# Gate and up product: a plain first chunk, another order, quarter loads, and two weight sums by adding transfers

## The edit

- Chunk 0 is computed with the eight plain products (near tokens first), so it needs no activation sums; the far products use negated activations, whose sign is taken back in the silu's scale and in the product.
- The last transposes of the out stage are interleaved with its last products and with chunk 0. No engine waits for the others at the two rendezvous around the up stage; they only report there.
- The seven products of chunks 1 to 10 run in another order, with four banks.
- Each chunk from 1 on is loaded as four 512 KB quarters plus one more copy of the upper gate quarter; s3 and s1 are made by two transfers of GpSimd's queue that add the upper up quarter and the lower up quarter to what lies there. VectorE makes s2 and s4.
- The first two units of the down product are split during the last chunk; the first down unit takes token tiles 2, 3, 0, 1.

```diff
+        def hat_turned_pe(pe, i, passed_by=None):
+            pe.wait_ge(S("ffn_hat"), i + 1)
+            for k in range(KD):
+                last = nc.tensor.transpose(ps[:, 2 * i + k // 4, (k % 4) * P:(k % 4 + 1) * P], xf_hat[:, i, k * P:(k + 1) * P], ident[:, :])
+                if k == 0 and passed_by:
+                    last.then_inc(S(passed_by), 1)
...
         def out_pe(pe):
...
             turned(2)
+            hat_turned_pe(pe, 0)
             product(2)
-            hat_turned(0)
             turned(3)
-            pe.drain().then_inc(S("chunk_free"), 1)
-            product(3)
-            for j in range(2):
-                pe.drain().then_inc(S("chunk_free"), 1)
-            for i in range(1, LT):
-                if i == LT - 1:
-                    pe.wait_ge(S("ffn_turn_free"), 2)
-                    keep_clock(0, 12)
-                hat_turned(i)
-            keep_clock(0, 22)
+            hat_turned_pe(pe, 1, "chunk_free")
+            product(3, 0)
+            hat_turned_pe(pe, 2)
+            product(3, 1)
...
-        UP_ORDER = ("b11", "t2", "b21", "t1", "t3", "b22", "t4")
-        UP_BANK = (0, 1, 0, 2, 1, 2, 1)
+        UP_ORDER = (("a11", "b11", 0), ("s1", "t1", 1), ("a22", "t4", 3), ("s2", "t2", 2), ("a12", "b21", 0), ("s4", "b22", 1), ("s3", "t3", 2))
...
         def up_sp(sp):
             for u in range(UP):
                 n, at = N_GU + u, slice(256 * u, 256 * (u + 1))
-                sp.wait_ge(S("chunk_free"), n + (3 if u else 1))
-                bring(sp, n, [(up_slot(ring, u)[:, :, 256 * h:256 * (h + 1)], t[w][0][:, at].rearrange("(k p) n -> p k n", p=P))
-                              for h, w in enumerate(("w_gate", "w_up"))])
+                if u < 2:
+                    sp.wait_ge(S("chunk_free"), (21, 24)[u])
+                if u:
+                    if u >= 3:
+                        sp.wait_ge(S("up_product"), up_done(u - 2, "s3"))
+                    sp.dma_start(up_weights(ring, u, "s3"), t["w_gate"][0][0:HB, at].rearrange("(k p) n -> p k n", p=P)).then_inc(S(f"up_base{u % 2}"), 16)
+                for c in range(2):
+                    for r, w in enumerate(("w_gate", "w_up")):
+                        if u >= 2 and c == 0 and r == 0:
+                            sp.wait_ge(S("up_product"), 7 if u == 2 else up_done(u - 2, "s1"))
+                        if u >= 2 and c == 1:
+                            sp.wait_ge(S("up_product"), 8 if u == 2 else up_done(u - 2, ("a12", "a22")[r]))
+                        sp.dma_start(up_quarter(ring, u, r, c), t[w][0][HB * c:HB * (c + 1), at].rearrange("(k p) n -> p k n", p=P)).then_inc(
+                            S(f"chunk_in{n % SLOTS}") if c else S(f"up_in{u % 2}"), 16)
+
+        def up_pool(pool):
+            for u in range(1, UP):
+                at = slice(256 * u, 256 * (u + 1))
+                for name, c in (("s3", 0), ("s1", 1)):
+                    if name == "s3":
+                        pool.wait_ge(S(f"up_base{u % 2}"), 16 * ((u + 1) // 2))
+                    else:
+                        up_front(pool, u)
+                    pool.dma_start(up_weights(ring, u, name), t["w_up"][0][HB * c:HB * (c + 1), at].rearrange("(k p) n -> p k n", p=P),
+                                   accum_op=ALU.add).then_inc(S(f"up_added{u % 2}"), 16)
+
+        def up_summed(eng, u):
+            eng.wait_ge(S(f"up_added{u % 2}"), 32 * ((u + 1) // 2))
+
+        def up_front(eng, u):
+            eng.wait_ge(S(f"up_in{u % 2}"), 32 * (u // 2 + 1))
...
+        def up_s2(dve, u):
+            if u >= 2:
+                dve.wait_ge(S("up_product"), up_done(u - 1, "s2"))
+            up_summed(dve, u)
+            up_front(dve, u)
+            up_sum(up_weights(ring, u, "s2"), up_quarter(ring, u, 1, 0), up_quarter(ring, u, 0, 0))
...
+        def up_plain_pe(pe):
+            near = (("a11", "b11", 0), ("a12", "b21", 0), ("a21", "b11", 1), ("a22", "b21", 1))
+            far = (("a21", "b12", 3), ("a22", "b22", 3), ("a11", "b12", 2), ("a12", "b22", 2))
+            for n, (w, x, b) in enumerate(near + far):
+                if n == 3:
+                    hat_turned_pe(pe, 3)
...
+                up_product_pe(ps[:, b, :], up_his(g), up_weights(ring_r, 0, w), (up_parts if n < 4 else up_far)[x], n % 2 == 0, 2 if n == 0 else 0)
...
         def up_act(act):
...
+                if u == UP - 1 and w == "a12":
+                    act.wait_ge(S("up_product"), up_done(u, "s2"))
+                    down_hi(act, 0)
+                if u == UP - 1 and w == "s4":
+                    act.wait_ge(S("up_product"), up_done(u, "a12"))
+                    down_hi(act, 1)
...
         def up_dve(dve):
...
+                if w == "a12":
...
+                    if more:
+                        up_s2(dve, u + 1)
...
+                if w == "s3":
...
+                        up_s4(dve, u + 1)
...
         def down_sp(sp):
             for j in range(UP):
                 n = N_DN + j
-                sp.wait_ge(S("chunk_free"), n + (3, 3, 2, 1)[min(j, 3)])
+                if j < 4:
+                    sp.wait_ge(S("up_product"), up_done(UP - 2, "s1") if j == 0 else up_done(UP - 1, ("s1", "s4", "s3")[j - 1]))
+                else:
+                    sp.wait_ge(S("chunk_free"), n + 1)
...
             out_pe(pe)
-            rendezvous(pe, "pe")
+            arrive(pe, "pe")
             up_pe(pe)
-            rendezvous(pe, "pe")
             down_pe(pe)
```

More of the change, by code:

```diff
@@ L363, in build @@
         hT_lo = [hT_r[:, k, 0:LAT] for k in range(KD)]
-        hid_hi = A_r(13312, 2, LAT)
+        hid_hi = [A_r(at + LAT * f, LAT) for at in (18432, 13312) for f in range(2)]
         hid_lo = A_r(2048, FT, LAT)
@@ L1216, in out_sp @@
                 load(sp, N_OUT + j, 0, wsplit(N_OUT + j, t["w_out"][0][:, j * HB:(j + 1) * HB], HB))
+        def hat_turned_pe(pe, i, passed_by=None):
[4 more added lines that the diff above has]
+                    last.then_inc(S(passed_by), 1)
+                if k % 4 == 3:
+                    last.then_inc(S("ffn_turn_acc"), 1)
         def out_pe(pe):
@@ L1225, in turned, with product @@
                         last.then_inc(S("o_turn_acc"), 1)
-            def product(i):
+            def product(i, *only):
                 pe.wait_ge(S("o_turn_free"), 2 * i + 2)
-                for j in range(2):
+                for j in only or range(2):
                     if i == 0:
@@ L1232, in product @@
                     mm(ps[:, 2 * i + j, :], [(hT[:, k, tok_of(i)], slot(N_OUT + j)[:, k, :]) for k in range(KD)]).then_inc(S("mix_acc"), 1)
[L1234 to L1239, removed]
             pe.sem_inc(S("unit_used"), 2)
@@ L1285, in out_act, with modulated_tile @@
         def out_act(act):
-            def modulated_tile(i):
-                for k in range(KD):
+            def modulated_tile(i, nk=KD):
+                for k in range(nk):
                     if k % 4 == 0:
@@ L1300, in out_act @@
                     post_square(act, i, j)
+                    if i == 3 and j == 0:
+                        modulated_tile(2)
+                        for g in (2, 3):
+                            up_hi(act, g)
                 post_root(act, "mix", i)
+                if i == 2:
+                    modulated_tile(1)
                 act.wait_ge(S("mix_x"), i + 1)
@@ L1308, in out_act @@
                         up_hi(act, g)
[L1309 to L1314, removed]
+                if i == 1:
+                    modulated_tile(0)
+            modulated_tile(3, 4)
         def out_dve(dve):
@@ L1345, in out_dve @@
-            for g in (2, 3):
-                up_lo(dve, g)
-            up_sums_dve(dve, 0)
+            post_tile(dve, "mix", y_out, 0, 0)
+            hat(0)
+            post_tile(dve, "mix", y_out, 0, 1)
+            hat(1)
+            for g in (0, 1):
+                up_lo(dve, g)
+            parts(0)
+            post_tile(dve, "mix", y_out, 0, 2)
+            hat(2)
+            parts(1)
+            dve.wait_ge(S("ffn_turn_free"), 6)
+            up_minus(dve, 0, "b12")
+            up_t3_sum(dve, 0)
@@ new lines, in out_dve @@
+            up_lo(dve, 2)
+            post_tile(dve, "mix", y_out, 0, 3)
+            up_lo(dve, 3)
+            hat(3)
+            up_minus(dve, 0, "b22")
+            for k in range(4, KD):
+                if k == 4:
+                    dve.wait_ge(S("ffn_turn_acc"), 2 * 3 + 2)
+                V.tensor_scalar(hT[:, k, tok_of(3)], ps[:, 7, (k - 4) * P:(k - 3) * P], cols[:, 32 + k:33 + k], cols[:, 24 + k:25 + k], ALU.mult, ALU.add)
+            dve.drain()
+            dve.wait_ge(S("ffn_turn_free"), 7)
@@ L1350, in build @@
+            up_minus(dve, 1, "b12")
+            up_t3_sum(dve, 1)
+            up_minus(dve, 1, "b22")
         N_GU, N_DN = 20, 31
         UP = FF // 256
-        UP_ORDER = ("b11", "t2", "b21", "t1", "t3", "b22", "t4")
-        UP_BANK = (0, 1, 0, 2, 1, 2, 1)
```

(266 more changed lines are left out.)

144 lines of the change are left out of this document (39 added, 105 removed).

## What the kernel has to compute

```python
def swiglu(h, w_gate, w_up, w_down):
    return (jax.nn.silu(h @ w_gate) * (h @ w_up)) @ w_down

x_lat = x_lat + m_lat[2][:, None] * rms_norm(y_lat, norm_mix_post[layer])
f_lat = swiglu(modulate(rms_norm(x_lat, norm_ffn_pre[layer]), m_lat[3], m_lat[4]),
               w_gate[layer], w_up[layer], w_down[layer])
x_lat = x_lat + m_lat[5][:, None] * rms_norm(f_lat, norm_ffn_post[layer])
```

## Baseline

| | before |
|---|---|
| median of 3 runs | 2723.96 us (2723.17 to 2732.25) |
| profiled execution: time, span | 2725.71 us, 2723.9 us |
| granted TensorE clock, mean | 0.971 |
| TensorE matmuls busy | 2539.3 us, 93% |
| VectorE busy | 1723.5 us, 63% |
| ScalarE busy | 1316.0 us, 48% |
| GpSimd busy | 185.0 us, 7% |
| DMA moved | 392.57 MB |

### One profiled run, no edit

How to read it: one execution, slowest core, us unless ns; L and a number is a source line. 1 busy time by engine, 2 the same in 40 slices (tenths; PEclk the granted TensorE clock), 3 DMA queues, 4 the chain that set the end, 5 groups by cost and what they waited for, 6 DMA issues and landing times.

```text
span 2723.9 us, 33139 instructions
## 1 busy us (share of the span) xinstructions
PE 2539.3 (93%) x12264; PEld 1898.9 (70%) x12264; DVE 1723.5 (63%) x2459; ACT 1316.0 (48%) x1885; POOL 185.0 (7%) x201
## 2 busy tenths in 40 slices
PE   6799888899999899899999999989989999999997
PEld 2587666499978577578876666646757887766664
DVE  6635576578843458544456888954854345688895
ACT  5423434444432443543234788725354333288883
POOL 0000000000000001000001222200100000122220
PEclk9899899999999999999998999999999999899999
DMA  9511100032223212022134999852202122399993
GB/s 343 187 62 63 36 1 1 31 94 94 93 97 108 95 63 92 1 95 91 62 113 159 367 353 356 306 205 74 82 32 93 62 93 80 142 317 367 365 356 134
DMA packets 198234, 392.57 MB, mean 144 GB/s; under 512 B 24127, under 2 KB 54863, under 8 KB 198095
## 3 DMA queue, kind: packets, MB, share of 16 engines
q1 hardware_dynamic: 170912, 340.55, 35.7%
q10 hardware_dynamic: 14831, 33.38, 3.3%
q0 software_dynamic: 12352, 16.81, 2.0%
HBM read 386.48 MB, written 29.36 MB: 153 GB/s over the span
## 4 chain that ended last, share of the span: by engine, by line
PE 65%; DVE 11%; DMA 4%; ACT 3%; issue 2%; DVEq 2%; ACTq 1%; SPq 0%; PEld 0%; POOLq 0%; PEldq 0%
PE banks L206 44%; PE banks L176 8%; DMA ring<-in_w_up 3%; PE banks L1495 3%; PE banks L3241 2%; DVE ring_parts L1435 1%; PE banks L182 1%; DVE ring_parts L3467 1%; DMA ring<-in_w_exp_up 1%; DVE ring L1393 1%; DVE arena L2413 1%; DVEq L2414 1%; DVE ring_parts L3473 1%; PE banks L2235 1%; PE banks L2886 1%
## 5 line engine op out<-in xcount | busy, mean ns | idle before, releaser
L206 PE MATMUL banks<-ring_parts,arena_parts 128*80 128x512 f32 (+2 forms) x1296 | 514.6, 397 | 0.0
L206 PE MATMUL banks<-hT_parts,arena_parts 128*128 128x512 f32 (+1 forms) x1248 | 447.8, 399 | 24.4 <-DVE ring_parts L236 8.7
L206 PE MATMUL banks<-arena_parts 128*128 128x512 f32 (+3 forms) x1280 | 410.9, 392 | 15.7 <-DVEq L167 9.9
L206 PE MATMUL banks<-hT_parts 128*128 128x512 f32 (+1 forms) x1024 | 405.2, 396 | 0.0
L206 PE MATMUL banks<-arena_parts,hT_parts 128*128 128x512 f32 (+1 forms) x1056 | 386.3, 395 | 5.5 <-DVEq L167 5.0
L3467 DVE TENSOR_TENSOR ring_parts<-ring,hT_parts 128x2048 fp32r<-128x2048 f32 x128 | 292.9, 2289 | 45.6 <-ACT hT_parts L3364 44.8
L206 PE MATMUL banks<-arena_parts,ring_parts 128*128 128x512 f32 (+1 forms) x816 | 315.8, 387 | 0.0
L206 PEld LDWEIGHTS banks<-hT_parts,arena_parts 128*128 128x128 f32 (+1 forms) x1248 | 217.3, 174 | 101.0 <-issue 13.5
L206 PEld LDWEIGHTS banks<-arena_parts 128*128 128x128 f32 (+2 forms) x1280 | 224.2, 175 | 87.5 <-DVEq L167 10.1
L206 PEld LDWEIGHTS banks<-ring_parts,arena_parts 128*80 128x80 f32 (+1 forms) x1296 | 216.2, 167 | 75.6 <-issue 0.7
L3364 ACT ACTIVATE hT_parts<-ring 128x2048 fp32r<-128x2048 f32 x124 | 237.0, 1911 | 30.8 <-DMA ring<-in_w_exp_up 17.8
(11 more groups left out here) (534 smaller groups left out, 3917.9 us busy)
## 6 DMA issues: line engine op xcount, KB each, us to landing
ring<-in_w_exp_gate SPq DMA_DIRECT2D x64, 1024.0 KB, 8.2
ring<-in_w_exp_up SPq DMA_DIRECT2D x64, 1024.0 KB, 10.7
ring<-in_w_exp_down SPq DMA_DIRECT2D x128, 512.0 KB, 5.0
ring<-in_w_in SPq DMA_DIRECT2D x58, 1024.0 KB, 7.2
ring<-in_w_mod SPq DMA_DIRECT2D x24, 1024.0 KB, 13.7
ring<-in_w_gate SPq DMA_DIRECT2D x11, 1024.0 KB, 5.4
ring<-in_w_up SPq DMA_DIRECT2D x11, 1024.0 KB, 7.9
ring<-in_w_down SPq DMA_DIRECT2D x22, 512.0 KB, 4.3
```

What stands on the lines that cost most here:

```text
L206: last = nc.tensor.matmul(out, l, r, start=start and i == 0, stop=stop and i == len(products) - 1)
```

## On the chip

New time over old: 0.9937, so faster.

| | before | after |
|---|---|---|
| median of 5 runs | 2726.26 us | 2709.3 us (2706.49 to 2713.24) |
| span of the profiled execution | 2723.9 us | 2710.4 us |
| TensorE matmuls busy | 2539.3 us | 2533.1 us |
| VectorE busy | 1723.5 us | 1689.9 us |
| GpSimd busy | 185.0 us | 213.6 us |

The ratio of the times is 0.9937, with a 95% interval of 0.9919 to 0.9955: 17.0 us faster.

What follows compares the result with a forecast made beforehand. The prediction took the gate and up product to be bound by TensorE. Gains of 17 us (start), 6 us (middle) and 5 us (end) summed to 28 us, giving 2696 us, range 2682 to 2732 us.

Steps and rivals of the forecast that it cites:

- The start: From the output projection's last product to the end of the first gate and up chunk: ends near 544 us, 17 us gained.
- The part on the plain chunk: Chunk 0 with plain products: tokens ready before 517.6 us, 23.0 us of products plus about 3 us of transposes.
- The middle: Chunks 1 to 9: earlier loads and two sums off VectorE bring 20.9 us per chunk to about 20.2, 6 us gained.
- The end: Gap between last gate and up product and down product, 5.9 us idle: splitting two units during the last chunk gains 5 us.
- The way to the other side: Strongest case against: additions of 9 us each cost every chunk some 4 us, 40 us in all, time about 2736 us.
- the lower price: Adding transfers in each chunk: two additions of 5 us, partly behind 10 us of loads, give 13 to 17 us.

## Review

### Why the prediction's range held and its parts missed

The forecast was 28 us faster, 2696 us, with 2682 to 2732 us as the range. The kernel became 17.0 us faster, 2709.3 us. The direction and the range held; the central value was 13 us too low. 11 us of that are gain that did not come, nearly all of it at one step, and 2 us are that the kernel before measured 2726.3 us in the later runs and not 2724.

**The main cause of the outcome.** The kernel is faster because TensorE lost three kinds of time in this stage, and each was cut: the empty stretch before the first product (by the plain first chunk, 4.7 us), small waits in every chunk (by the new order of the products and the fourth bank, 6.3 us), and the seam to the down product (6.0 us). It is not faster by more because the first cut was mostly given back. Two adding transfers of GpSimd's queue make two weight sums of chunk 1. That queue waited at the rendezvous for VectorE's end of the out stage (532.46 us), cleared semaphores one by one until 538.13 us, and only then issued them; they landed at 551.7 us, and VectorE had six more us of work queued behind them. TensorE, done with chunk 0 at 542.4 us, stood idle 15.5 us and came back at half clock. With only these two additions moved ahead of GpSimd's wait and its clearing, the kernel took 2693.96 us, 15.3 us less, and the wait before chunk 1 was 0.3 us. With them moved ahead of the clearing alone it took 2700.66 us, with a wait of 5.0 us.

VectorE's part in this was not run. It stood idle for the 19.3 us until the additions landed, and most of the six us of work behind them, the sums of activations, needs no addition. An estimate from these rows: with those sums first, the wait would have been some 4 us shorter.

**The start, predicted 17 us, measured 4.7.** The part on the plain chunk was right: it starts at 518.4 us instead of 539.55 and is done at 542.4 us, where about 544 was forecast. The failed step is the sentence that chunk 1 would follow at 544, perhaps 546, "as VectorE must sum and split activations for chunk 1 meanwhile". It counted VectorE's work and left out what GpSimd does ahead of its first addition: a wait and 5.5 us of clearing. Also the text that no engine waits at the two rendezvous around the up stage is not so: TensorE, ScalarE and VectorE only report there, but GpSimd still waits. Before the change this delayed nobody: the clearing began at 539.6 us, as TensorE began its first product, and GpSimd had nothing to do for that product. So no wait in the old profile showed it.

**The middle, predicted 6 us, measured 6.3, which is luck.** In the kernels whose additions were left out, chunks 1 to 10 took 199.9 us instead of 209.9, a gain of 10.0 us. In the changed kernel the half clock after the long wait and the 1.4 us wait before chunk 10 took 3.7 us of it back, and that left the number of the forecast. Nor is the reason the one it gave, loads released earlier and two sums fewer on VectorE. The loads are released at the same moment as before, the end of the chunk two before (580.1, 600.1 and 620.1 us, as chunks 2, 3 and 4 begin). With both sums back on VectorE, at 1.22 us each, and with whole loads of 1 MB, the chunks still followed one another every 20.0 us and TensorE waited for nothing (2694.0 us with the sums back, 2690.37 us with the whole loads too).

By elimination the new order of the products with the fourth bank is left. Before, TensorE stood idle 5.7 us in all for folds of a bank that the next product adds to. In the chain those folds stood behind VectorE's sums and splits for the next chunk, and these behind its load; the chunks came every 20.9 us. The order, the bank and VectorE's own new order (it now takes up the next chunk's sums at the fifth product, before at the second) were not run apart from each other. Nor does any run show what two sums fewer would give in the old order: there the last chunk, which has no next chunk to sum for, ran without a stop as well (20.1 us).

**The end, predicted 5 us, measured 6.0.** The gap of 6.0 us is closed. With the rendezvous alone put back TensorE waited 3.7 us, and 4.3 us came back in the median (2713.62 us). One term the forecast left out: after the gap, the first 37 down matmuls took 314 ns each, and without it 231 ns, some 3 us over the first 80 (an estimate from the two rates). It does not show in the total, since the rest of the program took longer in the profiled execution after the change.

**The way to the other side.** It was that the additions would be slow, 9 us each, and cost some 4 us in each chunk, 40 us in all. They were that slow: the median of the twenty was 9.0 us to landing, with 7.8 to 9.9 us in the middle chunks. Yet TensorE never waited for one there, as each addition had slack; the condition came true and its price did not. The additions that TensorE waited for took 12.15 us before chunk 1 and 11.53 us before chunk 10, where they met other transfers (the quarters of chunk 2, and two loads of the down weights); with nearly nothing beside it, the second one took 7.61 us. The Trainium skill, DMA: Bandwidth & Descriptors, section "SWDGE vs HWDGE vs iDMA", says that a DMA engine takes turns between GpSimd's queue and the hardware queues; by that an addition that meets quarters in flight lands later, and these figures agree. The forecast placed the risk in each chunk; it lay where the additions had no chunk to hide under. The 5 us that it took as the lower price rested on a misread row: GpSimd's gathers bring at most 80 rows of 4 KB, 320 KB, and not 512 KB.

### What to carry to other kernels

When work moves to an engine that was off the critical path, read what that engine's queue does just ahead of it: housekeeping that cost nothing (a rendezvous, 5.5 us of semaphore clearing) becomes part of the path. Issue the first transfers of a pipeline before such work, as the later ones hide behind products and the first ones do not. And before paying for relief of an engine, see whether it only comes late because of the order. Here the new order was enough: with VectorE's sums put back and without the additional 16 MB of transfers the kernel took 2694.0 us, and with the transfers kept but issued in time 2693.96 us. The adding transfers bought nothing, and issued late they cost 15 us.

### What the runs showed of the hardware

- An adding transfer of 512 KB in rows of 1 KB (HBM into SBUF) kept GpSimd busy 1.28 us to issue, and landed 7.6 us later with only the other addition beside it for most of that time, 7.8 to 9.9 us later in the middle chunks and 10 to 12 us later, once 15.8, at the crowded places; a plain quarter of the same size had a median of 5.2 us for the gate and 7.7 us for the up weights.
- An adding transfer held the DMA engines twice as long for each byte as the plain loads did. Between 515 and 770 us of the changed kernel (queue, kind: packets, MB, share of 16 engines), 10.49 MB took 25.8% and 30.41 MB took 38.2%:

```profile
q1 hardware_dynamic: 27552, 30.41, 38.2%
q0 software_dynamic: 10560, 10.49, 25.8%
```

- Clearing a semaphore took GpSimd's queue about 0.07 us, 5.5 us for the whole set.
- After an idle stretch of 15.5 us TensorE's granted clock was 0.50 for 4.1 us; after one of 3.7 us it was 0.61 over the next 7.1 us.
- The part of the program behind the up stage, whose code is the same in all kernels but for the first down units, took 1945 to 1953 us in the profiled executions (1948.9 us after the change, 1945.5 us with the clearing behind the additions). So a difference of a few us between two spans says nothing by itself; the stage's own chain does.
